# Attention weights loaded in pieces, convolution history copied later, one reduction moved behind the sample scores

**Trace summary.** How to read it: one execution, slowest core, us unless ns; L and a number is a source line. 1 busy time by engine, 2 the same in 40 slices (tenths; PEclk the granted TensorE clock), 3 DMA queues, 4 the chain that set the end, 5 groups by cost and what they waited for, 6 DMA issues and landing times.

```text
span 2918.6 us, 45974 instructions; the slowest of 8 cores (2894.6 to 2918.6 us)
## 1 busy us (share of the span) xinstructions
PE 2658.6 (91%) x17308; PEld 1299.4 (45%) x17308; DVE 1079.9 (37%) x1775; ACT 713.8 (24%) x1325; POOL 156.4 (5%) x159
## 2 busy tenths in 40 slices
PE   4999988788872999978989999999999999999998
PEld 2345544344431455534434444444444444444443
DVE  4443153534442121203311122243463644635535
ACT  4443343434452111115432100041001001010013
POOL 0000111111111000000000000000000000000000
PEclk9999989898976999999999999999999999999999
DMA  8296457575548687753235545545543535344433
GB/s 217 45 189 107 88 126 168 139 152 145 151 138 171 126 147 143 138 120 54 39 54 101 103 75 123 95 71 110 80 79 63 83 59 87 58 87 59 82 64 123
DMA packets 224932, 310.60 MB, mean 106 GB/s; under 512 B 8928, under 2 KB 168416, under 8 KB 220017
## 3 DMA queue, kind: packets, MB, share of 16 engines
q0 software_dynamic: 161328, 163.65, 37.4%
q1 hardware_dynamic: 63391, 144.03, 16.5%
HBM read 399.74 MB, written 48.74 MB: 154 GB/s over the span
## 4 chain that ended last, share of the span: by engine, by line
PE 82%; DMA 7%; ACT 4%; issue 3%; DVE 2%; SPq 1%; DVEq 0%; ACTq 0%; POOLq 0%
PE bank L823 64%; PE tbank L1010 2%; PE bank L1010 2%; DMA S0q<-sg_in 2%; PE tbank L999 2%; PE bank L1139 2%; PE bank L978 2%; PE bank L999 2%; PE tbank L978 2%; PE bank L1241 1%; DMA S0p<-sg_in 1%; DMA sct<-sc_in 1%; DMA p_x<-x_pre 1%; DMA m_x<-x_main 1%; DMA wslot<-w_in 1%
## 5 line engine op out<-in xcount | busy, mean ns | idle before, releaser
L823 PE MATMUL bank<-hfT,wslot 128*128 128x512 bf16 (+1 forms) x3072 | 473.8, 317 | 0.0
L823 PE MATMUL bank<-hT,wslot 128*128 128x512 bf16 (+1 forms) x2560 | 470.4, 345 | 3.6 <-SPq L2443 2.6
L823 PE MATMUL bank<-wslot,fT 128*128 128x512 bf16 x1920 | 422.0, 379 | 0.0
L2196 DVE TENSOR_TENSOR x<-bank,x 128x512 f32<-128x512 f32 x480 | 330.2, 691 | 92.8 <-DVE x L2196 49.9
L823 PEld LDWEIGHTS bank<-hfT,wslot 128*128 128x128 bf16 x3072 | 230.5, 98 | 243.9 <-issue 2.9
L823 PEld LDWEIGHTS bank<-hT,wslot 128*128 128x128 bf16 x2560 | 218.0, 99 | 243.8 <-issue 11.3
L823 PEld LDWEIGHTS bank<-wslot,fT 128*128 128x128 bf16 x1920 | 186.9, 98 | 225.9 <-issue 3.3
L1723 ACT ACTIVATE xs<-bank 128x512 f32<-128x512 f32 (+1 forms) x192 | 84.2, 471 | 797.4 <-PE bank L823 796.5
L2184 DVE SCALAR_TENSOR_TENSOR fT<-bank,xs 128x512 bf16<-128x512 f32 (+1 forms) x192 | 97.1, 532 | 373.1 <-ACT xs L1723 373.0
L823 PE MATMUL bank<-oT,wslot 128*128 128x512 bf16 (+1 forms) x768 | 118.9, 317 | 0.4 <-ACT mixT L1640 0.2
L823 PE MATMUL bank<-cb,wslot 128*128 128x512 bf16 (+1 forms) x768 | 118.6, 317 | 0.0
(11 more groups left out here) (262 smaller groups left out, 2792.4 us busy)
## 6 DMA issues: line engine op xcount, KB each, us to landing
wslot<-w_ff POOLq DMA_DIRECT2D x31, 2048.0 KB, 16.6
wslot<-w_in POOLq DMA_DIRECT2D x22, 2048.0 KB, 20.6
u<-ub SPq DMA_DIRECT2D x256, 100.0 KB, 6.3
wslot<-w_in POOLq DMA_DIRECT2D x24, 1024.0 KB, 17.6
S0p<-sg_in SPq DMA_DIRECT2D x32, 512.0 KB, 4.8
sg_s<-S0p SPq DMA_DIRECT2D x32, 512.0 KB, 3.8
S0q<-sg_in SPq DMA_DIRECT2D x24, 512.0 KB, 5.3
sg_s<-S0q SPq DMA_DIRECT2D x24, 512.0 KB, 3.8
```

The source lines that it names most:

```text
L823: ins = e.matmul(out, lhsT=l, rhs=r, start=(i == 0), stop=(i == n - 1))
L2196: e.tensor_tensor(out=x1[tb][:, cg * 512:(cg + 1) * 512], in0=pbank[B.of[key]], in1=x1[tb][:, cg * 512:(cg + 1) * 512], op=ALU.add).then_i ...
```

**Old kernel.**

| what | value |
|---|---|
| time, median of 3 runs | 2931.63 us |
| the profiled execution, its own time | 2920.11 us |
| its span on the slowest core | 2918.6 us (all cores 2894.6 to 2918.6) |
| TensorE busy | 2658.6 us, 91% |
| VectorE, ScalarE, GpSimd busy | 37%, 24%, 5% |
| 770 to 878 us (head 3): TensorE busy, granted clock, DMA share | 88.34 of 108 us, 0.84, 0.44 |
| 890 to 950 us (end of the attention): the same | 8.56 of 60 us, 0.55, 1.00 |
| 950 to 1100 us (convolution): the same | 148.22 of 150 us, 0.99, 0.75 |

**Computes.**

```python
h = rmsnorm(x, g_norm1)
z = h @ w_in                       # q, k, v, g, a_lr, glu_a, glu_b, gate_a, gate_b
o, s_gla_new = gla_chunked(q, k, v, log_a, s_gla)   # 4 heads, state 256 x 512 each
o = rmsnorm(o, g_gla_norm).reshape(B, T, GLA_DV_TOTAL) * jax.nn.silu(g)
y_a = o @ w_o_gla
u = glu_a * jax.nn.sigmoid(glu_b)
u_ext = jnp.concatenate([s_conv, u], axis=1)        # s_conv: the last 30 rows
c = layernorm(depthwise_conv31(u_ext, w_dw) + b_dw, g_ln, b_ln)
y_b = jax.nn.silu(c) @ w_pw2
s_conv_new = u_ext[:, -(CONV_WIDTH - 1):]           # samples: 26 old rows, 4 new
x = x + (jax.nn.sigmoid(gate_a) * y_a + jax.nn.sigmoid(gate_b) * y_b) @ w_out
hf = rmsnorm(x, g_norm2)
x = x + jnp.square(jax.nn.relu(hf @ w_ff1)) @ w_ff2
```

**Patch.** Four things are altered. The loads of q/k, v and gate weights of heads 1 to 3 are cut into four pieces of 512 KB, one issued after each of certain sample steps (0 to 3 for q/k, 4 to 7 for v, 11 to 14 for the gates; q/k of a head are now loaded in the head just before it). The first two convolution weights are issued in head 3 behind its sample steps 3 and 14, not after the last step. The HBM-to-HBM copy of the old convolution rows moves from the start of the convolution to the MLP, with a semaphore of its own. The sum of squares of the samples' outputs of head h-1 (`square_sum`) comes after the second gate product of head h and not ahead of its sample scores; the scores of its first prompt block come after the fourth product, not the second.

```diff
-            loads.append((("qk", h), [(w_in_v[:, :, C_Q + h * 256:C_Q + (h + 1) * 256], 0, 256),
-                                      (w_in_v[:, :, C_K + h * 256:C_K + (h + 1) * 256], 256, 256)]))
-        loads.append((("v", h), [(w_in_v[:, :, C_V + h * 512:C_V + (h + 1) * 512], 0, 512)]))
-        loads.append((("g", h), [(w_in_v[:, :, C_G + h * 512:C_G + (h + 1) * 512], 0, 512)]))
+            loads.append((("qk", h), [(w_in_v[:, 8 * j:8 * j + 8, c:c + 256], c0, 256, 8 * j) for j in range(2)
+                                      for c, c0 in ((C_Q + h * 256, 0), (C_K + h * 256, 256))]))
+        for kind, c in (("v", C_V + h * 512), ("g", C_G + h * 512)):
+            if h:
+                loads.append(((kind, h), [(w_in_v[:, 4 * j:4 * j + 4, c:c + 512], 0, 512, 4 * j) for j in range(4)]))
+            else:
+                loads.append(((kind, h), [(w_in_v[:, :, c:c + 512], 0, 512)]))
...
                 if n == 0:
-                    if h:
-                        square_sum(h - 1)
                     scores(h, 8)
-                if n == 1:
-                    scores(h, 0)
+                if n == 1 and h:
+                    square_sum(h - 1)
                 if n == 2:
                     intra(h)
+                if n == 3:
+                    scores(h, 0)
...
-        for key in (("wk", 0), ("wk", 1), ("wv", 0), ("wv", 1), ("qk", 0), ("wv", 2), ("wv", 3), ("v", 0), ("g", 0), ("qk", 1)):
+        for key in (("wk", 0), ("wk", 1), ("wv", 0), ("wv", 1), ("qk", 0), ("wv", 2), ("wv", 3), ("v", 0), ("g", 0)):
             load(key)
...
-            for s in range(4):
+            for s in range(16):
                 masked_keys(h, s)
-            if h < 3:
-                load(("v", h + 1))
-            for s in range(4, 12):
-                masked_keys(h, s)
-            if h < 3:
-                load(("g", h + 1))
-            for s in range(12, 16):
-                masked_keys(h, s)
-            if h < 2:
-                load(("qk", h + 2))
+                if h < 3:
+                    if s < 4:
+                        load(("qk", h + 1), slice(s, s + 1))
+                    elif s < 8:
+                        load(("v", h + 1), slice(s - 4, s - 3))
+                    elif 11 <= s < 15:
+                        load(("g", h + 1), slice(s - 11, s - 10))
+                elif s == 3:
+                    load(("glu", 0))
+                elif s == 14:
+                    load(("glu", 1))
...
         barrier(e, 3)
-        e.dma_start(out=sc_s[:, 0:26, :], in_=sc_in[:, 4:30, :]).then_inc(st_sc.sem, 16)
...
         gains(g_fin, y_gb, y_gbp, ld_gy.sem)
+        e.dma_start(out=sc_s[:, 0:26, :], in_=sc_in[:, 4:30, :]).then_inc(st_old.sem, 16)
         e.wait_ge(*y_ok.at(8))
```

More of the change, by code:

```diff
@@ L393, in build_program @@
     st_sc = Tally(nc, "s_st_sc", 16)
+    st_old = Tally(nc, "s_st_sc_old", 16)
     sq_ok = Tally(nc, "s_act_sq")
@@ L565, in build_program @@
             if n == 0:
-                if h:
-                    plan_one(("ssq", h - 1), 0, rda)
                 plan_one(("AS", h), 0, rdd)
-            if n == 1:
+            if n == 1 and h:
+                plan_one(("ssq", h - 1), 0, rda)
+            if n == 3:
                 plan_one(("A", h, 0), 0, rdd)
@@ L785, in build_program @@
         ub_z.plan(i)
-    st_sc.plan("old")
+    st_old.plan(0)
     for cc in range(16):
@@ L1573, in act_gla @@
                 projected(("g", h, c, t))
-                if n == 0 and h:
+                if n == 1 and h:
                     root_os(h - 1)
@@ L2021, in dve_gla @@
             masked(h, 8)
-            masked(h, 0)
             if h:
@@ L2025, in dve_gla @@
             intra_os(h)
+            masked(h, 0)
             for n in range(4, len(gates_at_start(h))):
@@ L2284, in pool_program, with load @@
     def pool_program(e):
-        def load(key):
-            parts = dict(loads)[key]
+        parts_of = dict(loads)
+        def load(key, pieces=None):
+            parts = parts_of[key]
             if key == ("qk", 0):
@@ L2296, in load @@
                 e.wait_ge(*(pj if last[0] in ("k", "v", "g") else mm).at(last))
-            for src, c0, n in parts:
-                dst = slot4(key) if c0 < 0 else slot(key)[:, :, c0:c0 + n]
+            for src, c0, n, *k0 in (parts if pieces is None else parts[pieces]):
+                if c0 < 0:
+                    dst = slot4(key)
+                elif k0:
+                    dst = slot(key)[:, k0[0]:k0[0] + src.shape[1], c0:c0 + n]
+                else:
+                    dst = slot(key)[:, :, c0:c0 + n]
                 e.dma_start(out=dst, in_=src).then_inc(ld_w[slot_of[key]].sem, 16)
@@ L2313, in pool_program @@
         for h in range(4):
-            for s in range(4):
+            for s in range(16):
                 masked_keys(h, s)
-            if h < 3:
-                load(("v", h + 1))
-            for s in range(4, 12):
-                masked_keys(h, s)
-            if h < 3:
-                load(("g", h + 1))
-            for s in range(12, 16):
-                masked_keys(h, s)
-            if h < 2:
-                load(("qk", h + 2))
-        for key in [k for k, _ in loads if k[0] not in ("wk", "wv", "qk", "v", "g")]:
+                if h < 3:
[9 more added lines that the diff above has]
+                    load(("glu", 1))
+        for key in [k for k, _ in loads if k[0] not in ("wk", "wv", "qk", "v", "g") and k not in (("glu", 0), ("glu", 1))]:
             if key == ("f1", 1, 0):
@@ L2439, in sp_program @@
             e.dma_start(out=y_main[b * 128:(b + 1) * 128, :], in_=x1[b]).then_inc(st_y.sem, 16)
+        e.wait_ge(*st_old.end())
         e.wait_ge(*st_y.end())
```

**Outcome.** The edit saved 1.1% of the run time.

The changed kernel took 2896.89 us (median of 4 runs) against 2931.77 us (median of 4 runs): a ratio of 0.9886, with a 95% interval of 0.9863 to 0.9908, or 33 us less. Ratios and traces here leave out executions in which a die ran at a lowered clock, and with the copy put back only two others remain, so that kernel has no interval.

The account below looks back on a forecast made before the run. The prediction took TensorE, 91% busy, to bound the kernel and counted its idle time in the attention and at its end: -20.6 - 15 - 8 + 8 + 2 = about -34 us, giving 2898 us, range 2874 to 2920.

Parts of the forecast that it names:

- The copy's move: Start of the convolution: without the old-row copy ahead of it, the first history load falls from 28.05 to 7.4 us, -20.6 us.
- meets weight loads that have slack there, 2 us at most: In the MLP: the copy of the old convolution rows would delay weight loads not needed at once, +2 us at most.
- The term left out of the sum: Barrier before the convolution: the last state store, 12.71 us, speeds up with the first convolution weight loaded earlier; not counted.
- a few microseconds: Size given to the gain at the barrier before the convolution from loading the first convolution weight earlier; left uncounted.
- Their price in head 3: Head 3 of the attention: the first convolution weight runs among state loads on the chain, costing one long state load, +8 us.
- The pieces: Attention: 512 KB weight loads delay state loads less, so about half the 29.3 us wait on the decay bank goes, -15 us.
- The load of 13.18 us: Attention: a sample state load, median 5.3 us, right after a 2 MB weight load, holding ScalarE in its cast.
- The squared sums: Attention, three heads: the 8.5 us wait on the root of the squared sums falls behind two gate products, -8 us.

**Why the prediction was right in its sum and wrong in two terms.**

The forecast was 2898 us, 34 us less than before; measured were 2896.89 us and 33 us less (ratio 0.9886, 0.9863 to 0.9908). That the two agree to 1 us is luck: two terms were each off by a dozen microseconds or more, with opposite signs. The barrier between the attention and the convolution gave 32.7 us on the mean core where 20.6 were counted, and the MLP took 17.9 us where 2 were counted.

**The main cause of the gain is the attention, not the barrier: the weights loaded in pieces and the squared sums moved back.** The first three of the four heads end 21.2 us earlier on the mean core (786.5 to 765.3 us). With the weights loaded whole and at their old places again the gain there shrinks by 12.4 us, with the old order of the squared sums by 8.3 us, which together is 20.7 of the 21.2 us (one execution each, and executions of the same code differed there by up to 4.8 us). In time, each of the two undone raised the ratio to the kernel before, from 0.9886 to 0.9966 (0.9943 to 0.9990) and to 0.9940 (0.9920 to 0.9960). What follows the end of head 2 mostly cancels: 6.9 us more in head 3, 32.7 us less from there to the convolution, 17.9 us more in the MLP, 7.9 us less in all.

**The copy's move, taken as the largest term (-20.6 us), was worth nothing on net.** At the barrier its size was right: moved alone in the kernel before, it cut the stretch from the last state store to the convolution from 42.8 to 22.2 us, by 20.6 us. But that kernel's ratio was 1.0008 (0.9999 to 1.0018): TensorE now waited 16.9 us on the mean core, up to 21.6 us on one, for weights in the MLP, where it had not waited before.

**The step that failed: that the copy "meets weight loads that have slack there, 2 us at most".** It put the copy's price in the MLP at 2 us and gave no slack for it. The slack was 6.6 us on the slowest core (the load landed 26.5 us after issue and was wanted after 33.06), and beside the 3328 KB copy and the gain loads (a gain vector spread over all rows, there in every kernel) the 2 MB load took 54.0 us. TensorE waited 21.8 us on the slowest core and 17.9 us on the mean one; with the copy left out no core waited, the load took 25.1 us and the ratio fell to 0.9829 (0.9810 to 0.9847). The page before gives 16.6 us as the median landing of the 31 MLP weight loads, but the one load that the copy would meet already stood at 26.5 us. The Trainium skill, "DMA: Bandwidth & Descriptors", section "Issuing engines are not separate DMA queues", says that transfers started by different engines run on the same 16 DMA engines and interleave. The trace agrees: the copy was on SyncE's queue, the load on GpSimd's, and the load took twice as long (54.0 against 26.5 us).

**The term left out of the sum: what the early convolution weights give at the barrier.** In the changed kernel the stretch from the last state store to the convolution fell to 10.1 us, 12.1 us below the 22.2 us that the copy's move alone reached. With those weights loaded late again it was 19.9 us. I called it "a few microseconds" and left it out. Their price in head 3 was sized well: 8 us forecast, 8.4 us by undoing it (119.7 to 111.3 us). So in the trace the early weights give 1.4 us more than they cost; with them undone the ratio was 0.9919 (0.9896 to 0.9942), which overlaps the changed kernel's.

**The pieces:** 15 us forecast, 12.4 us in the trace, about 23 us in time (0.9966 against 0.9886, each interval some 14 us wide). The mechanism, ScalarE held up in the cast of a state that loads late, was right: its longest waits for state loads in heads 1 and 2 fell from 13.3 and 12.6 us (the two groups of buffers) to 9.7 and 8.2 us, on the slowest core of each kernel. (The load of 13.18 us that the forecast took as its case went out 10.3 us after the 2 MB weight load, not at once behind it.) Which of TensorE's waits would shrink was not. The wait on ScalarE's read of the decay bank, which I meant to halve, was 26.2 us with whole loads and 20.0 to 24.4 us in the four kernels that have the pieces and the moved sums (mean of the cores, to the end of head 2). The larger and surer share, 9.4 to at most 1.9 us, came from the wait on the normed attention outputs, which I had not counted. Size and place of the loads changed together, and no run parts them.

**The squared sums:** 8 us forecast, the 8.5 us of waiting on their root are gone, and undoing it cost 12.3 us by the end of head 3 (16 us in time). Part of what exceeds the wait is TensorE's clock. With the old order back, heads 1 and 2 took 6.7 us longer on the mean core: 3.0 us of idle time, and 3.6 us in which the same products took longer, 269.9 us at a granted clock of 0.944 against 266.3 us at 0.954. The same is seen from the kernel before to the changed one. These two stretches hold most of heads 1 and 2 (start and end, length, busy us of TensorE, its weight loads, VectorE, ScalarE and GpSimd with counts, granted clock, DMA share, GB/s), before, then after, on the slowest core of each:

```profile
470.00:630.00 160.00, 134.26 (x817) 69.85 (x816) 66.58 (x116) 63.54 (x126) 19.39 (x20) 0.93 0.64 148
630.00:790.00 160.00, 136.85 (x814) 70.31 (x813) 66.89 (x116) 64.64 (x126) 20.30 (x21) 0.93 0.63 149
```

```profile
470.00:630.00 160.00, 143.29 (x870) 73.60 (x869) 70.80 (x123) 67.91 (x131) 27.00 (x31) 0.96 0.66 158
630.00:790.00 160.00, 142.60 (x881) 74.93 (x879) 69.36 (x124) 70.81 (x135) 22.77 (x27) 0.96 0.62 148
```

TensorE was granted 0.96 of its clock in place of 0.93. A wait taken away thus came with more than its length here; that the fewer waits are what raised the clock is argued, not shown.

Open is whether the copy is better off at its old place in the changed kernel: with it put back there the two times were 2886.73 and 2888.46 us, a ratio of about 0.987, which lean that way. Open is also how the parts split exactly: undone one by one, the pieces (0.0080) and the squared sums (0.0054) alone add up to 0.0134 of the time, more than the whole gain of 0.0114.

**What to carry to other kernels.**

A transfer that nobody waits for is not free wherever it is put: look for the loads that run in the same stretch, and compare the landing time of those very loads, not the median of all, with the time at which their data is wanted. When a blocking transfer is taken away, look at what else shares the engines in that stretch, since that sets how much comes back. And a right sum proves no term: undo each part alone.

**What the runs showed of the hardware that was not expected.**

One 2 MB weight load on GpSimd's queue took 54.0 us beside a 3328 KB HBM-to-HBM copy on SyncE's and the gain loads, and 25.1 us beside the gain loads alone (means of the eight cores: 50.1 and 24.9 us). How long TensorE waited for it differed between the cores of one execution, from 3.6 to 23.3 us, though all cores run the same program. Core 3, with 3.6 us, issued its copy at 1901.27 us after its own first instruction, the other cores 9 us or more later by the same count. Its stretch from 1901 to 1911 us shows 311 GB/s, against 192 GB/s on core 1 in the ten microseconds after its own copy went out:

```profile
1901.00:1911.00 10.00, 10.00 (x60) 5.04 (x59) 2.08 (x4) 2.82 (x4) 0.00 (x0) 1.00 1.16 311
```

```profile
1922.00:1932.00 10.00, 10.00 (x60) 5.04 (x59) 2.67 (x4) 2.81 (x4) 0.00 (x0) 1.00 1.04 192
```

One might think that the cores' copies slow one another and that the first to copy gets through quickly. That is not shown: each core's times count from its own start, and with the copy moved alone in the kernel before, the core that issued it first by this count (1934.6 us) waited 14.0 us, and one that issued it at 1944.1 us waited 6.1 us. In the wait itself TensorE, idle from 1942 us on, was granted 0.50 of its clock from 1952 to 1964 us on core 1, its lower level of 1.2 GHz.
